# Swapping the stationary and moving operands of the decode attention's value products

### What is the reference?

```python
p_c = masked_softmax(jnp.einsum('bqgrd,bngd->bgrqn', qp, kc) * scale, cmp_end[None, :] <= qpos[:, None])
o_c = jnp.einsum('bgrqn,bngd->bqgrd', p_c, vc)          # br 0: compressed rows
...
o_s = jnp.einsum('bgrqn,bgqnd->bqgrd', p_s, vs)         # br 1: cached pages + new tokens
...
o_w = jnp.einsum('bgrqk,bkgd->bqgrd', p_w, vw)          # br 2: window + new tokens
g = gates.reshape(B, Q, N_KV, R, 3)
out = g[..., 0:1] * o_c + g[..., 1:2] * o_s + g[..., 2:3] * o_w
```

### What was edited?

The value products of the decode steps exchange their operands. Before, a 128x32 piece of `PT` was the stationary operand and a 128x128 value tile was moving, with the result in 32 partitions by 128 columns. Now the value tile is stationary and the 32 columns of `PT` move, with the result in 128 partitions (channels) by 32 columns. The number of matmuls stays the same. The result is already turned, so the copy to `so`, the transpose and their two semaphores go, and the eight copies to `hbT` read PSUM columns 0 to 127. The loops over pages and sequences are also exchanged.

```diff
--- before.py
+++ after.py
@@ -119,7 +119,7 @@
 assert AL_REST_AT + (NFH - AL_FIRST) * N <= LATE["ml"][1]
 SLAB_W = max(MIX_AT + max(MIX_W, NSA_W), LATE_W + N)
 
-PER_LAYER = {"so_copied": 2, "so_turned": 2, "up_scaled": NFF, "silu_ready": NFF, "scales_landed": 16, "small_landed": 16, "raw_ready": 1, "page_arranged": 16, "sel_landed": 256,
+PER_LAYER = {"up_scaled": NFF, "silu_ready": NFF, "scales_landed": 16, "small_landed": 16, "raw_ready": 1, "page_arranged": 16, "sel_landed": 256,
              "win_landed": 16, "stored": 32, "cstored": 64, "history_ready": 1, "v_used": 3, "if_copied": 5, "if_turned": 1, "w1_used": 8, "dn_used": 20,
              "wh_ready": 117, "wl_ready": 117, "xh_ready": 8, "xl_ready": 16, "t_ready": 8, "th_ready": 8,
              "ha_high_ready": 4, "ha_low_ready": 4, "hb_high_ready": 4, "hb_low_ready": 4, "act_ready": 22, "u_stored": 16,
@@ -270,7 +270,6 @@
 
         raw = cut(NSA, "raw", "p (v l n) -> p v l n", v=2, l=STRIDE)
         knew = cut(NSA, "knew", "p (v n) -> p v n", v=2)
-        so = cut(NSA, "qrT")[:, 4 * N - 2 * P:4 * N].rearrange("p (a n) -> p a n", a=2)
         stage = cut(NSA, "stage", "p (a v n) -> p a v n", a=4, v=2)
         winp = cut(NSA, "raw")[:, 0:DECB * 2 * NPG * P].rearrange("p (b v j s) -> p b v j s", b=DECB, v=2, j=NPG)
         selp = cut(NSA, "selp", "p (b j v s) -> p b j v s", b=DECB, j=NPG, v=2)
@@ -325,8 +324,6 @@
         pair_free = [sem(f"pair_free{s}") for s in range(4)]
         up_scaled = sem("up_scaled")
         silu_ready = sem("silu_ready")
-        so_copied = sem("so_copied")
-        so_turned = sem("so_turned")
         small_landed = sem("small_landed")
         scales_landed = sem("scales_landed")
         page_landed = [sem(f"page_landed{i}") for i in range(4)]
@@ -1084,26 +1081,19 @@
                 _, hb, _, _, (br,), _ = STEPS[k]
                 x = chunks_of(k)[0][0]
                 if k - 1 in ENDS:
-                    if STEPS[k - 1][0] is None:
-                        turn_output(STEPS[k - 1][1])
                     pe.wait_ge(hb_ready, since(layer, hb_ready, outputs_before(k)))
                 pe.wait_ge(t_free[x % 2], since(layer, t_free[x % 2], x // 2 + 1))
                 if br == 0:
-                    mm = pe.matmul(ps[:, 7, 0:P], PT[:, x % 2, 0:P], vcs, start=False, stop=True)
+                    mm = pe.matmul(ps[:, 7, 0:P], vcs, PT[:, x % 2, 0:P], start=False, stop=True)
                 else:
-                    pe.matmul(ps[:, 7, 0:P], PT[0:NS, x % 2, 2 * P:3 * P], vkv[0:NS, TT, (br - 1) * P:br * P], start=(br == 1), stop=False)
-                    for j in range(NPG):
-                        for b4 in range(4):
-                            b = 4 * hb + b4
+                    pe.matmul(ps[:, 7, 0:P], vkv[0:NS, TT, (br - 1) * P:br * P], PT[0:NS, x % 2, 2 * P:3 * P], start=(br == 1), stop=False)
+                    for b4 in range(4):
+                        b = 4 * hb + b4
+                        for j in range(NPG):
                             v = selp[:, b, j, 1, :] if br == 1 else winp[:, b, 1, j, :]
-                            mm = pe.matmul(ps[32 * b4:32 * b4 + 32, 7, 0:P], PT[:, x % 2, j * P + 32 * b4:j * P + 32 * b4 + 32], v,
+                            mm = pe.matmul(ps[:, 7, 32 * b4:32 * b4 + 32], v, PT[:, x % 2, j * P + 32 * b4:j * P + 32 * b4 + 32],
                                            start=False, stop=False)
                 mm.then_inc(o_done, 1)
-
-            def turn_output(hb):
-
-                pe.wait_ge(so_copied, since(layer, so_copied, hb + 1))
-                pe.transpose(ps[:, 7, P:2 * P], so[:, hb, :], ident).then_inc(so_turned, 1)
 
             def compress(v):
                 for u in range(4):
@@ -1151,7 +1141,6 @@
                     (samp_scores if STEPS[k + 3][0] is None else att_scores)(k + 3)
                 (samp_out if STEPS[k][0] is None else att_out)(k)
 
-            turn_output(1)
             pe.wait_ge(exp_done, since(layer, exp_done, NSTEP))
             pe.wait_ge(hb_ready, since(layer, hb_ready, len(ENDS)))
             for m in range(KC):
@@ -1399,11 +1388,8 @@
                 if i is not None:
                     act.copy(hbT[:, :, i * P:(i + 1) * P], ps[:, 7, :].rearrange("p (r t) -> p r t", r=R)).then_inc(hb_ready, 1)
                 else:
-                    hb = STEPS[k][1]
-                    act.copy(so[:, hb, :], ps[:, 7, 0:P]).then_inc(so_copied, 1)
-                    act.wait_ge(so_turned, since(layer, so_turned, hb + 1))
                     for kv in range(NKV):
-                        o = ps[kv * HD:(kv + 1) * HD, 7, P:2 * P].rearrange("p (b g r t) -> p b g r t", b=4, g=NKV, r=R)
+                        o = ps[kv * HD:(kv + 1) * HD, 7, 0:P].rearrange("p (b g r t) -> p b g r t", b=4, g=NKV, r=R)
                         d = hbT[kv * HD:(kv + 1) * HD, :, SEQ + 16 * g:SEQ + 16 * g + 16].rearrange("p r (b t) -> p b r t", b=4)
                         for b4 in range(4):
                             ins = act.copy(d[:, b4], o[:, b4, kv])
```

### What did one profiled run look like?

How to read it: one execution, slowest core, us unless ns; L and a number is a source line. 1 busy time by engine, 2 the same in 40 slices (tenths; PEclk the granted TensorE clock), 3 DMA queues, 4 the chain that set the end, 5 groups by cost and what they waited for, 6 DMA issues and landing times.

```text
span 2104.1 us, 34452 instructions
## 1 busy us (share of the span) xinstructions
PE 1985.4 (94%) x14458; PEld 1793.1 (85%) x14458; DVE 998.9 (47%) x1694; ACT 674.5 (32%) x1297; POOL 102.8 (5%) x146
## 2 busy tenths in 40 slices
PE   6999998879999999999989998988899999999997
PEld 5875884569999999999978668845799999999996
DVE  6325656733346442444362456566333554424444
ACT  4432336752223221222234313466322332212221
POOL 0012112000000000000000221110000000000000
PEclk9987897989999999999999879889899999999998
DMA  5311244012222222222221013520222222222211
GB/s 196 102 40 51 74 145 149 1 41 91 91 86 86 91 89 96 91 91 88 64 93 61 31 48 103 172 86 1 67 85 91 91 81 91 91 87 85 91 51 43
DMA packets 47531, 174.17 MB, mean 83 GB/s; under 512 B 6442, under 2 KB 6474, under 8 KB 46930
## 3 DMA queue, kind: packets, MB, share of 16 engines
q1 hardware_dynamic: 40178, 142.70, 20.9%
q0 software_dynamic: 7200, 29.27, 4.1%
HBM read 161.36 MB, written 14.71 MB: 84 GB/s over the span
## 4 chain that ended last, share of the span: by engine, by line
PE 83%; DVE 8%; ACT 5%; issue 2%; DMA 1%; POOLq 0%; POOL 0%; DVEq 0%; SPq 0%; ACTq 0%
PE ps L796 60%; PE ps L758 3%; ACT slab L1382 2%; DVE stat L1745 2%; PE ps L1117 2%; PE ps L911 1%; PE ps L834 1%; PE ps L836 1%; PE ps L835 1%; DVE rstd L1676 1%; PE ps L925 1%; PE ps L945 1%; PE ps L1030 1%; PE ps L1011 1%; ACT slab L1392 1%
## 5 line engine op out<-in xcount | busy, mean ns | idle before, releaser
L796 PE MATMUL ps<-xh,late_w 128*128 128x272 f32 x3840 | 645.9, 289 | 1.8 <-ACT slab L1409 1.8
L796 PEld LDWEIGHTS ps<-xh,late_w 128*128 128x128 f32 x3840 | 545.3, 190 | 2.5 <-issue 2.3
L1513 DVE TENSOR_TENSOR late_w<-ring,late_w 128x1024 fp32r<-128x1024 f32 x196 | 240.3, 1226 | 645.3 <-ACT late_w L1218 645.3
L1218 ACT CAST late_w<-ring 128x1024 fp32r<-128x1024 f32 x196 | 205.3, 1047 | 716.8 <-PE ps L796 716.7
L796 PE MATMUL ps<-xl,late_w 128*128 128x272 f32 x1920 | 397.5, 289 | 0.0
L796 PEld LDWEIGHTS ps<-xl,late_w 128*128 128x128 f32 x1920 | 303.4, 190 | 0.0
L796 PE MATMUL ps<-ah,late_w 128*128 128x272 f32 x1408 | 234.7, 288 | 0.0
L796 PEld LDWEIGHTS ps<-ah,late_w 128*128 128x128 f32 x1408 | 198.8, 188 | 0.0
L1382 ACT ACTIVATE slab<-ps,stat 128x31 f32<-128x31 f32 (+5 forms) x204 | 84.4, 450 | 92.8 <-DVE stat L1745 92.8
L796 PE MATMUL ps<-mh,late_w 128*128 128x272 f32 x576 | 98.9, 288 | 0.0
L796 PEld LDWEIGHTS ps<-mh,late_w 128*128 128x128 f32 x576 | 82.4, 189 | 0.1
(11 more groups left out here) (319 smaller groups left out, 2977.3 us busy)
## 6 DMA issues: line engine op xcount, KB each, us to landing
ring<-in_W SPq DMA_DIRECT2D x258, 512.0 KB, 3.5
slab<-in_pages POOLq DMA_DIRECT2D x64, 128.0 KB, 2.6
slab<-in_c POOLq DMA_DIRECT2D x8, 512.0 KB, 3.9
out_sC<-slab POOLq DMA_DIRECT2D x8, 512.0 KB, 3.0
slab<-in_win POOLq DMA_DIRECT2D x2, 2048.0 KB, 8.1
out_oldwin<-in_cwin POOLq DMA_DIRECT2D x2, 2016.0 KB, 14.5
xT<-in_xT SPq DMA_DIRECT2D x8, 272.0 KB, 4.8
out_y<-slab SPq DMA_DIRECT2D x8, 272.0 KB, 2.1
```

Of the source, the lines that this page charges most:

```text
L796: mm = pe.matmul(out[:, a, :], w[:, k * P:(k + 1) * P], x[:, a * NHALF:(a + 1) * NHALF], start=start, stop=stop)
L1218: act.copy(hi, ring[:, u % RING, 0:hi.shape[1]]).then_inc(wh_ready, 1)
L1513: dve.tensor_tensor(lo, ring[:, u % RING, 0:hi.shape[1]], hi.bitcast(F32), ALU.subtract).then_inc(wl_ready, 1)
```

### What were the times without the change?

| | |
|---|---|
| median of 3 runs | 2105.95 us (2105.92 to 2110.76) |
| profiled execution's own time, and span | 2105.95 us, 2104.1 us |
| mean granted TensorE clock | 0.945 of full speed |
| PE busy | 1985.4 us (94%), 14458 matmul records |
| DVE, ACT, POOL busy | 998.9 us, 674.5 us, 102.8 us |
| chain that ended last, by engine | PE 83%, DVE 8%, ACT 5%, issue 2%, DMA 1% |
| L796 in that chain | 60% |

### What happened to the run time?

Change in run time: +0.59%.

| | before | changed |
|---|---|---|
| median | 2105.97 us (5 runs, 2105.92 to 2110.99) | 2118.99 us (5 runs, 2118.05 to 2124.28) |
| ratio | | 1.0059, 95% interval 1.004 to 1.008 |
| profiled execution's own time, and span | 2105.95 us, 2104.1 us | 2122.95 us, 2121.1 us |
| mean granted clock | 0.945 | 0.936 |

The change made the kernel slower, by 12.4 us by the ratio. On another chip the same pair gave 1.0078 (1.0052 to 1.0104). The profiled execution of the changed kernel was 4 us above its median, so its later times lie somewhat too far from those of before.

A forecast was written before the change was run, and what follows sets the result against it. Second halves were bound by a TensorE-ScalarE chain, first halves by softmax and weight splitting on VectorE and ScalarE. 0.8 + 9.6 - 3.2 = +7.2 us, less about 4 us from the clock, left about +3: 2109 us, range 2102 to 2115.

The forecast's parts named there:

- The removed copy and turn, 3.2 us: Decode halves' chain: dropping copy to `so`, turn and two hand-overs saves 0.80 us in each of four halves, 3.2 us.
- The second halves: Second decode halves, lower clock: sixteen full loads take 3.4 us against 1.01, +2.4 us a step, 9.6 us for four.
- The first halves, 0.8 us: First decode halves: 1.3 us more TensorE time a step, mostly in slack; 0.4 us a layer on the path, 0.8 in all.
- The clock's give-back, 4 us: Decode steps and first L796 products: fewer TensorE gaps raise its clock earlier and give back about 4 us.

The follow-up runs named there:

- second profiled execution: The changed kernel with nothing altered, profiled again on another chip; this execution took 2115.51 us, against a median of 2121.87 us there (ratio 1.0078).

### Why was the prediction wrong?

I had forecast 2109 us with a range of 2102 to 2115 us; measured were 2119 us. The direction was right and the time lay outside the range. The change exchanges the operands of the decode attention's value products, so that a full 128x128 value tile is loaded for 32 moving columns, and in return drops a copy and a transpose in each half of each layer.

**The main cause.** Full loads meet a low clock. Most of the eight steps of page and window products run wholly with TensorE's clock at its lower level (1.2 GHz, granted clock 0.50), all but the first of a layer. There sixteen loads of 128 columns take 3.62 us instead of the 0.64 to 1.08 us that sixteen loads of 32 columns took, and the steps stand on the path. Loads and moving columns were varied one at a time, each time with the copy and the turn left out:

| stationary columns | moving columns | time over that of before |
|---|---|---|
| 32 | 128 (the old products) | 0.9982 (0.9969 to 0.9996) |
| 32 | 32 | 0.9981 (0.997 to 0.9992) |
| 128 | 128 | 0.9986 (0.9972 to 1.0001) |
| 128 | 32 (the change) | 1.0059 (1.004 to 1.008), on another chip 1.0078 (1.0052 to 1.0104) |

With narrow loads the kernel is faster than before by about what the copy and the turn are worth, though its second halves run at the lower level. Full loads with 128 columns moved made the decode attention 3.0 us longer than before, copy and turn already saved. But there the clock came back after each fall, and the long products behind the attention took 4.4 us less. With full loads and 32 columns moved the attention was 13.0 us longer and the long products gained little or nothing, and that makes the 12 us.

**The removed copy and turn, 3.2 us: right.** Leaving them out alone gave a gain of 0.8 to 6.5 us. In the trace of that kernel the three halves that ran at the clock of before were 0.83 us shorter each, against 0.80 us in the forecast.

**The second halves: right.** I had put a step at 3.4 us against 1.01 us on the chain, at the lower clock; it was 3.55 us. (The 3.4 us came from dividing a piece of the chain, 0.85 us, by a row of the timeline, 0.49 us; the timeline has 0.90 us for the same transposes at the lower level, which gives 3.6 us, and 3.62 us is what it shows for a step.) A second half grew by 3.98 us in both layers, and by my terms it should have grown by 2 x 2.4 - 0.8 = 4.0 us. With the exchange in the second halves alone the kernel was 7.0 us slower.

**The first halves, 0.8 us: the larger of the two steps that failed.** I had assumed the upper clock there, at which a step takes 1.95 us, and put 0.4 us a layer on the path. Instead the clock fell around the first step (at 440.3 us, within it, in the first layer of the profiled execution), the steps took 2.95 and 3.62 us there, and ScalarE's copies and VectorE's masks and maxima had to wait for them. Net of the copy and turn, a first half grew by 2.38 and 2.64 us, so about 3.3 us a layer of product time came onto the path and not 0.4: 6.6 us in the place of 0.8. How much it is depends on where the clock falls. In the second profiled execution the first halves grew by 3.36 us, where the clock was down from their start, and by 0.61 us, where the first step still ran at the upper level (1.97 us). The slack at the upper clock I had judged well: with 128 columns moved, the first layer's first half stayed at that level and was 0.63 us shorter than before, so the full loads cost 0.17 us of the 0.80 us saved.

**The clock's give-back, 4 us: the other step that failed.** I had reasoned that TensorE with fewer gaps gets its clock back earlier. It had fewer gaps. In the changed kernel's second profiled execution it was busy 12.00 us of 12.00 us, from 433 to 445 us, at a granted clock of 0.50 throughout. In the first one the clock rose only 5.8 us (first layer) and 5.3 us (second) into the long products that follow the attention, where before it rose 5.7 and 4.0 us into them: nothing was given back. In the second it rose 3.7 and 2.8 us into them, which is worth about 1.6 us, an estimate (half of the 3.2 us less at the lower level). The lower level lasted 31 us a layer (24 us once in four) instead of 17 us. Without the give-back and with the first halves at their measured size, my own sum is 2 x 3.3 + 9.6 - 3.2 = 13.0 us, and 13.0 us is what the four halves grew by in the traces (2.38 + 3.98 + 2.64 + 3.98). In the second execution they grew by 11.9 us.

Both steps rest on one assumption, that the clock would stay up where it had been up and would come back sooner. The price of a step at either level was right: 1.97 us against my 1.95 us, and 3.55 us against my 3.4 us.

Two pages bear on this. The Trainium skill, "TensorE: Matmul & The Clock Gate", section "What's actually happening", says that the default state is throttled and activity releases the throttle. The trace agrees in the long products, 5.8 us into which the clock rose; it does not agree in the 12 us of the decode attention in which the profile has TensorE busy throughout at a granted clock of 0.50. The same page, section "LDWEIGHTS (loading the stationary operand)", has a load cost its columns / 1.2 in ns, an estimate of 107 ns for 128 and 27 ns for 32. A record here took 1.97 us / 16 = 123 ns and 0.69 us / 16 = 43 ns at the upper level, each with the last record's tail in it: near the estimate for 128 columns, well above it for 32. At the lower level it took 3.62 us / 16 = 226 ns with 128 columns, about twice the estimate, and the measurement decides. The Trainium skill, "TensorEngine Tiling (Array Packing)", section "Performance Considerations", recommends for a moving operand of 32 columns to swap the operands and tile by columns; the kernel before has just that form, and the traces agree, with 0.64 us against 1.97 us at the upper level and 1.08 us against 3.62 us at the lower. That gain lies in the narrow loads: with 32 stationary columns all in one strip a step took 0.69 and 1.06 us.

**Left open.** What in the products of 128 stationary and 128 moving columns brings the clock back was not found: 64 moving columns did nothing that could be seen, and 128 moving columns with 32 stationary ones, the old products, did not bring it back either. Nor is it known why the clock falls when it does: in the first halves it fell before the first product step in some executions, with old products and with new. Whether the narrow products of before were also helped by going to four strips of the array at once was not tried with 128 moving columns; with 32 moving columns one strip was enough.

### What carries over to other kernels?

Where products are this small, try the operand with few columns as the stationary one: a step of sixteen f32 records took 0.64 us with 32 columns stationary and 128 moving, and 1.97 us the other way round at the same clock. With two such steps in a half, a transpose and a copy of 0.80 us on the path can be the cheaper way. Price such products at the lower clock if that is where they may end up, and do not count on a busier TensorE to raise it: look in a window of the trace for how the clock behaved under products of the same shape. Where full loads cannot be avoided, compare also a version with more columns moved: here four times the columns took 15 us less by the ratios (1.0059 and 0.9986), though with sums that a real kernel would have to throw away.

### What did the runs show of the hardware that was not expected?

TensorE stayed at the lower clock level through 12 us without a gap (busy 12.00 us of 12.00 us, clock 0.50) while it ran products of 128 stationary and 32 moving columns, with transposes and narrow score products between. With 128 columns moved, the clock rose from 0.50 to 1.00 at 446.5 us, as such a step of 3.68 us was ending, and the next step took 2.05 us. With the old products, 32 stationary and 128 moving columns, and the copy and turn left out, it stayed down for 24 us, from 437.7 to 461.6 us, through four steps of 1.08 us.

At the upper level, sixteen records with full loads took 1.97 us with 32 moving columns and 2.05 us with 128, so 96 columns more cost 0.08 us a step; at the lower level they took 3.62 us and up to 3.78 us.
